# Gate units in five places of a mixer chunk instead of seven, with three reorderings beside them

**Profiler page.** The page is one execution under the profiler, slowest core; times in us unless marked ns, Lnnn a source line. Parts: engine busy times, 40 slices in busy tenths (PEclk is TensorE's granted clock), DMA queues, the critical chain, the costliest instruction groups (busy, mean ns, idle before and its releaser), DMA issues.

```text
span 2976.7 us, 43575 instructions
## 1 busy us (share of the span) xinstructions
PE 2892.4 (97%) x16354; PEld 2763.6 (93%) x16354; DVE 1770.2 (59%) x2548; ACT 1371.9 (46%) x2367; POOL 659.2 (22%) x939
## 2 busy tenths in 40 slices
PE   8999989999999988999999999999999999999997
PEld 7888779989988978999999999999999999999997
DVE  4222246766767646655477655776557765577654
ACT  3222234544555444455365454554545545455443
POOL 2111011111111121122123221232212322134222
PEclk9999989999999988999999999999999999999998
DMA  5343256555655453443534544345443454334433
GB/s 165 125 135 103 88 161 200 183 149 184 227 177 161 129 193 97 165 126 113 160 112 140 154 147 154 112 141 154 147 152 114 140 154 148 118 118 123 129 120 79
DMA packets 248307, 423.92 MB, mean 142 GB/s; under 512 B 38882, under 2 KB 162210, under 8 KB 248098
## 3 DMA queue, kind: packets, MB, share of 16 engines
q1 hardware_dynamic: 245986, 421.00, 45.8%
q10 hardware_dynamic: 2112, 0.13, 0.0%
HBM read 356.31 MB, written 65.77 MB: 142 GB/s over the span
## 4 chain that ended last, share of the span: by engine, by line
PE 61%; ACT 1%; DVE 1%; DMA 1%; issue 1%; POOL 0%; SPq 0%; DVEq 0%; POOLq 0%; ACTq 0%
PE f_ps L1901 41%; PE f_ps L1906 20%; DMA f_sgi<-gate_rows 0%; PE f_st L1913 0%; DVE f_rinv L2119 0%; DMA both_high<-gate_rows 0%; DMA both_high<-in_w_out 0%; ACT f_wh L1963 0%; DVE f_ml L2114 0%; DVE both_low L2123 0%; ACT f_hh L1989 0%; ACT f_mh L1993 0%; ACT L1972 0%; ACT both_high L1982 0%; SPq L1836 0%
## 5 line engine op out<-in xcount | busy, mean ns | idle before, releaser
L2098 DVE TENSOR_TENSOR f_wl<-both_high,f_wh 128x1024 fp32r<-128x1024 f32 (+2 forms) x460 | 541.4, 1177 | 139.7 <-ACT f_wh L1963 134.0
L1901 PE MATMUL f_ps<-f_xh,f_wh 128*128 128x416 f32 x1760 | 618.9, 352 | 3.3 <-DVE f_xl L2132 3.2
L1901 PE MATMUL f_ps<-f_xl,f_wh 128*128 128x416 f32 x1760 | 619.2, 352 | 0.0
L1963 ACT ACTIVATE f_wh<-both_high 128x1024 fp32r<-128x1024 f32 (+2 forms) x460 | 442.1, 964 | 279.6 <-PE f_ps L1906 271.3
L1906 PE MATMUL f_ps<-f_xh,f_wl 128*128 128x416 f32 x1760 | 367.9, 351 | 0.0
L1901 PEld LDWEIGHTS f_ps<-f_xh,f_wh 128*128 128x128 f32 x1760 | 330.3, 188 | 11.4 <-DVE f_xl L2132 4.2
L1901 PEld LDWEIGHTS f_ps<-f_xl,f_wh 128*128 128x128 f32 x1760 | 331.4, 188 | 3.9 <-issue 0.6
L1906 PEld LDWEIGHTS f_ps<-f_xh,f_wl 128*128 128x128 f32 x1760 | 329.9, 188 | 2.3
L2151 DVE SCALAR_TENSOR_TENSOR both_high<-both_high,f_taps 128x416 f32<-128x416 f32 (+2 forms) x264 | 154.3, 598 | 296.6 <-ACT both_high L2015 296.4
L1901 PE MATMUL f_ps<-f_gh,f_wh 128*128 128x416 f32 x880 | 310.9, 353 | 5.9 <-issue 5.9
L1901 PE MATMUL f_ps<-f_gl,f_wh 128*128 128x416 f32 x880 | 310.4, 353 | 0.0
(11 more groups left out here) (298 smaller groups left out, 5082.5 us busy)
## 6 DMA issues: line engine op xcount, KB each, us to landing
both_high<-in_w_up SPq DMA_DIRECT2D x220, 512.0 KB, 3.7
both_high<-in_w_dn SPq DMA_DIRECT2D x120, 384.0 KB, 3.1
both_low<-in_w_gate SPq DMA_DIRECT2D x80, 512.0 KB, 4.3
both_high<-in_w_br SPq DMA_DIRECT2D x40, 512.0 KB, 3.9
both_high<-in_w_out SPq DMA_DIRECT2D x40, 512.0 KB, 3.6
gate_rows<-gsgo SPq DMA_DIRECT2D x98, 208.0 KB, 3.1
f_sgi<-gate_rows SPq DMA_DIRECT2D x52, 208.0 KB, 4.0
proj_rows<-both_high SPq DMA_DIRECT2D x12, 900.0 KB, 4.5
```

The costliest lines, as they stand in the source:

```text
L1901: pe.matmul(ps[n][:, 0:TB], wh[s][:, (col + k) * P:(col + k) * P + P], x[:, k0 + k, :], start=(k == 0 and x is xhi), stop=False)
L1963: act.activation(wh[v % WS][:, 0:w], raw[s][:, 0:w], ACT.Copy).then_inc(ev("w_hi"), 1)
L2098: dve.tensor_tensor(wl[n][:, 0:w], raw[s][:, 0:w], wh[n][:, 0:w].bitcast(F32), ALU.subtract).then_inc(ev("w_lo"), 1)
```

**Starting point.**

- median of the runs: 2975.91 us
- profiled execution: 2978.47 us, span 2976.7 us, granted clock 0.985
- PE busy over the span: 2892.4 us (97%)
- DVE, ACT, POOL busy: 1770.2, 1371.9, 659.2 us
- stretch 512 to 548 us (chunk n = 3): PE busy 34.90 of 36.00, PEclk 1.00
- stretch 660 to 697 us (most of chunk n = 7): PE busy 35.16 of 37.00, PEclk 0.91
- stretch 733 to 770 us: PE busy 36.76 of 37.00, PEclk 1.00
- stretch 916 to 952 us (chunk n = 14): PE busy 33.78 of 36.00, PEclk 1.00

**Reference program.**

```python
proj = rmsnorm(x, g_mix) @ w_in                       # q, k, v, output gate mo, gates, aq, ak, av, gt
# mLSTM, in chunks of 128 positions
s   = (qs @ k.T) * exp(dmat - m)
num = iscale * (qs @ C0) + s @ v
den = iscale * (qs @ n0) + sum(s)
h   = num / max(|den|, exp(-m))
C_new = decay * C0 + (w * k).T @ v
h_m = h * rsqrt(mean(h * h) + EPS) * g_mhead          # head norm
h_m = h_m * sigmoid(mo)
# sliding window attention, 8 heads, 128 queries against 256 keys
q, k = rope(aq), rope(ak)
p   = exp(scores - mx);  p = p / (sum(p) + exp(sink - mx))
h_a = p @ v
mixed = sigmoid(ga) * (h_m @ w_a) + sigmoid(gb) * (h_a @ w_b)
# then the output projection and the causal ConvFFN
```

**Change tried.** The halves of a chunk stand in five places (2, 2, 2, 3, 2) instead of seven (1, 3, 1, 1, 2, 1, 2). On TensorE the second transposition of probabilities follows the intra-chunk product directly, the second product with values and the state product stand together, and the transposes of the next chunk come ahead of the transpose of the normed heads. On VectorE the first probabilities are normalised ahead of the second scores, the rotation of the next chunk's queries moves up to stand ahead of the third place, and the state update moves behind the head norm. On GpSimd the next queries are summed ahead of the squares of the head norm. No operation is added or removed.

```diff
-SLOTS = (1, 3, 1, 1, 2, 1, 2)
+SLOTS = (2, 2, 2, 3, 2)
@@ tensor
             mix_pe_intra(pe, n, q)
+            mix_pe_ptr(pe, n, q, 1)
             units_pe(pe, n, 3)
-            mix_pe_ptr(pe, n, q, 1)
+            mix_pe_pv(pe, n, q, 1)
             mix_pe_cup(pe, n, q)
-            units_pe(pe, n, 4)
-            mix_pe_pv(pe, n, q, 1)
-            units_pe(pe, n, 5)
-            mix_pe_hm(pe, n, q)
             if n < N:
                 mix_pe_tr(pe, n + 1, 1 - q)
-            units_pe(pe, n, 6)
+            mix_pe_hm(pe, n, q)
+            units_pe(pe, n, 4)
@@ vector
             units_dve(dve, n, 0)
+            mix_dve_pn(dve, n, q, 0)
             mix_dve_sm(dve, n, q, 1)
-            mix_dve_pn(dve, n, q, 0)
             units_dve(dve, n, 1)
             mix_dve_inter(dve, n, q)
             mix_dve_pn(dve, n, q, 1)
+            if n < N:
+                rotate(dve, n + 1, 1 - q)
             units_dve(dve, n, 2)
             mix_dve_h(dve, n, q)
             units_dve(dve, n, 3)
-            if n < N:
-                rotate(dve, n + 1, 1 - q)
-            mix_dve_c(dve, n, q)
-            units_dve(dve, n, 4)
             mix_dve_h2(dve, n, q)
             if n < N:
                 mix_dve_mask(dve, n + 1, 1 - q)
             mix_dve_h3(dve, n, q)
-            units_dve(dve, n, 5)
+            mix_dve_c(dve, n, q)
             if n < N:
                 mix_dve_low(dve, n + 1, 1 - q)
...
-            units_dve(dve, n, 6)
+            units_dve(dve, n, 4)
@@ scalar
             mix_act_ha(act, n, q, 0)
+            mix_act_pt(act, n, q, 1)
             units_act(act, n, 3)
-            mix_act_pt(act, n, q, 1)
-            units_act(act, n, 4)
             mix_act_ha(act, n, q, 1)
-            units_act(act, n, 5)
+            if n < N:
+                mix_act_tr(act, n + 1, 1 - q)
             mix_act_hm(act, n, q)
             if n < N:
-                mix_act_tr(act, n + 1, 1 - q)
                 mix_act_decay(act, n + 1, 1 - q)
...
-            units_act(act, n, 6)
+            units_act(act, n, 4)
@@ gpsimd
-            mix_pool_h1(pool, n, q)
             if n < N:
                 pool_qk(pool, n + 1, 1 - q)
+            mix_pool_h1(pool, n, q)
             mix_pool_h2(pool, n, q)
```

**Forecast.** TensorE was taken to set the time in the chunk loop (470 to 1050 us), busy for all but about 2%, so only gaps could change. Terms 5 + 4 - 6 - 2 gave about 1 us saved: 2975 us, range 2965 to 2984.

**After the run.** New time over old: 1.006, so slower.

The changed kernel takes 2994.31 us (median of five runs, 2992.05 to 2998.13) against 2976.14 us for the kernel before in the same runs: a ratio of 1.006 with a 95% interval of 1.0045 to 1.0075. It is 18.2 us slower. The profiled execution, the slowest of the five, took 2998.13 us, span 2996.3 us; so its rows lie some 4 us above the median.

The account below looks back on a forecast made before the run.

Parts of the forecast that it names:

- the wait for the normed heads should go: TensorE's 3.2 us wait in the chunk loop goes, as the next chunk's transposes come first; 4 us saved with small waits.
- small waits: TensorE's small waits for probabilities may go too; 4 us saved together with the wait for the normed heads.
- odd chunks: Second scores and rotation in odd chunks also wait for a weight conversion on ScalarE; may cost another 2 us.
- The switches: TensorE switches between units and small steps: two fewer places in 16 chunks, 32 switches at 0.15 us each, 5 us saved.
- The changes of span: TensorE waits 3, 2, none and 6 us in chunks 3, 7, 10 and 14: 11 against 5.2, 6 us lost.
- The clock: TensorE's clock at the changes of span: as much again as before, within the 6 us lost.
- The stated other side: Merging saves its full 0.25 us per switch, VectorE keeps its lead at the changes of span, clock doesn't fall: 2965 us.

**Why the prediction was wrong.**

The forecast was 2975 us, no change, with a range of 2965 to 2984. The time was 2994.3 us.

**The main cause.** A place is a slot between the small steps of a chunk, which all engines fill with the same half units. The change puts the head norm on VectorE behind the low parts of a place that holds three half units. In even chunks the second of these low parts waits 3.68 us for a ScalarE conversion that can only follow TensorE's own progress in that place; behind it stand the square sum, the power on GpSimd and the normed heads, for which TensorE then waits 1.15 us in even chunks and 2.96 us in chunk 10. In the kernel before, the heads of an even chunk were ready 2.1 us before TensorE came for them. With the square sum and the mask moved ahead of these low parts, and nothing else changed, the kernel took 2978.5 us instead of 2994.3: 15.8 of the 18.2 us. Even chunks fell from 36.76 to 35.37 us, and the wait for the heads went from 11.0 us to none. A part of the fall may be the clock: in the profiles the chunk after the gating work (n = 13) went from 41.03 to 38.67 us with its wait unchanged and its granted clock at 1.00 instead of 0.92, and one profile of each kernel can't say whether the moved order brought that. The Trainium skill, "TensorE: Matmul & The Clock Gate", section "Architectural detail: the array is 16× 32×32, not 1× 128×128", says that the queues of ScalarE and VectorE are strictly first in, first out; the trace agrees, since the square sum starts at 651.04 us, right after the waiting low part, though GpSimd had finished its input by 647.11 us (645.15 + 1.96).

**The step that failed: "the wait for the normed heads should go".** The prediction took it as 3.2 us saved (4 us with small waits) because the next chunk's transposes now stand ahead of it on TensorE. These give it about 1.2 us (652.02 to 653.22 in chunk 6). It looked at the consumer's queue only. On the producer's queue the norm had stood behind a place with two halves; in even chunks the one low part there waits for nothing, in odd chunks it waits 1.58 us (chunk 5), and TensorE then waited 0.24 us for the heads. Now it stands behind the one place with three halves, which in even chunks has two low parts, the second of them with the wait of 3.68 us. The wait was 11.0 us instead of 0, and the time that hangs on it was 15.8 us.

**A second term sized too small: odd chunks.** The prediction gave 2 us to the low parts of odd chunks that wait for ScalarE. With the first place's low part moved behind the second scores the kernel took 2984.4 us: that order costs 10.0 us. In odd chunks that low part waits 2.9 us for its ScalarE conversion, which stands behind the exponentials, and all the softmax work stands behind it; the mechanism was seen, its size was not. In chunk 13, where VectorE was late already, this made TensorE wait 2.38 us and in chunk 3 it lengthened a wait that there was anyway.

**The switches: right, and a little larger.** The prediction estimated 5 us saved by merging small steps, 0.15 us for each of 32 switches. With both moves on VectorE made, plain even chunks take 35.38 us against 35.79 before; TensorE is busy for all of either, at a granted clock of 1.00, with the same instructions. So its order is worth 0.41 us a chunk, 0.2 us for each of two switches, an estimated 6.6 us over 16 chunks. TensorE's order is the same in the changed kernel, where the gain is more than paid away in the waits; that its reordered small steps have no part in it was not tested.

**The changes of span: the total near, in part by luck.** Foreseen were 3, 2, 0 and 6 us of waiting in chunks 3, 7, 10 and 14, 5.8 us more than before, and nothing more for the clock, so 6 us lost. Measured were 6.58, 1.43, 0 and 4.03 us: 12.0 against 11 foreseen, since an excess in chunk 3 offsets a shortfall in chunk 14. The prediction had the last and the first half of two spans in one place in chunks 3, 7 and 14; by the sizes they are so in 3, 7 and 10, while in chunk 14 one place ends with the one and the next begins with the other. In chunk 10 the low parts of the input came in time, but they and their ScalarE conversions stand ahead of the head norm there, and TensorE waited 2.96 us for the heads instead of 1.15. Chunks 3 and 14 became 7.7 and 4.6 us longer and chunk 7 5.5 us shorter, 6.8 us together, with a wait of 1.14 us for the heads in chunk 14 among them. Chunk 3 was worse than foreseen because the odd-chunk wait adds to the rotation there; with the low part moved its wait fell to 4.11 us.

**The clock: put at no change, and it changed.** The chunk rows show 3.5 us of full-speed time not granted before, all in chunk 7, and 11.9 us after, in chunks 3, 10, 13 and 14. With both moves on VectorE made it is 5.1 us, from granted clocks of 0.92 in chunk 3 (42.52 us) and 0.96 in chunk 14 (41.42 us), so in one profile of each kernel most of the increase goes with the two orders.

**Why the losses add up to more than 18 us.** The two orders on VectorE cost 22.4 us together (2971.9 us with both mended). Against them stand the merged steps, 6.6 us, and the waits for the heads that the kernel before had, 3.2 us; the changes of span take part of that back, and the kernel with both mended is 4.0 us faster than the kernel before. The three terms for switches, waits and changes of span summed to 3 us saved (5 + 4 - 6). How each loss divides between a wait and the half clock behind it was not separated.

**The stated other side.** The strongest way out was put on the fast side, 2965 us. The slow side, a chain through VectorE's queue in every even chunk, was not priced, though the diff has what it takes to see it: the head norm's place and the sizes (2, 2, 2, 3, 2).

**What to carry to other kernels.**

When independent work is interleaved by places on all engines alike, ask of each place what its helper on the other engines waits for: a low part that waits for TensorE's progress in the same place holds up everything behind it on its engine, as here for 3.68 us. Put the links of the chain that TensorE needs next ahead of such helpers, and count a place's halves at both parities. Check a merged or moved step first on the producer's queue, and only then on the consumer's.

**What the runs showed of the hardware.**

What follows a wait of TensorE is not always the same. In chunk 13 the same wait of 2.38 us for the same scores stands in two kernels. In the changed kernel the transposes behind it (start, us, engine, line, operation), in a chunk with a granted clock of 0.92:

```profile
898.70 1.94 PE L980 MATMUL p<-cst,sm 128*128 128x128 f32 x8 [2.38 <-DVE sm L1066]
```

In the kernel with the head norm's square sum moved, the same step, and the window of its chunk 13:

```profile
885.64 1.06 PE L980 MATMUL p<-cst,sm 128*128 128x128 f32 x8 [2.38 <-DVE sm L1066]
```

```profile
872.13:910.80 38.67, 36.09 (x253) 32.84 (x253) 26.22 (x47) 19.74 (x44) 6.53 (x7) 1.00 0.51 158
```

The eight transposes took 1.94 us in the one and 1.06 us in the other, and the chunk 41.03 us with the clock at 0.92 and 38.67 us with it at 1.00; some 0.3 us of that difference is the moved order, which shortens the plain odd chunks from 36.11 to 35.79 us. In the changed kernel the granted clock was 1.00 while TensorE was busy from 893.00 to 896.30 us, 0.91 over the wait from 896.30 to 898.70, and 0.50 from 898.70 to 900.70. So a wait of this length does not always bring a slow stretch. What TensorE did earlier differs as well: the changed kernel had a wait of 1.15 us in chunk 12, the other had none. Why the clock fell in the one and not in the other stays open.

The same wait can also cost differently: with the low part of the first place moved, alone or together with the square sum, chunk 3 waits 4.11 us; it took 41.16 us at a granted clock of 0.96 with that move alone and 42.52 us at 0.92 with both. When a slow stretch comes, the unit's matmuls start 0.35 us apart and not 0.19, as in chunk 10 of the changed kernel after its wait of 2.96 us:

```profile
806.37 0.55 PE L725 MATMUL pp<-gxh,gwl 128*128 128x416 f32 x1
806.72 0.55 PE L725 MATMUL pp<-gxh,gwh 128*128 128x416 f32 x1
...
809.89 0.35 PE L725 MATMUL pp<-gxl,gwh 128*128 128x416 f32 x1
810.08 0.35 PE L725 MATMUL pp<-gxh,gwl 128*128 128x416 f32 x1
```

These are the two levels of 1.2 and 2.4 GHz. The Trainium skill, "TensorE: Matmul & The Clock Gate", section "Wait — 56ns, not 53.3ns?", puts the distance of matmuls at their columns divided by 1.2 GHz at the lower clock; for 416 columns that is an estimate of 0.347 us, and the trace agrees with 0.35. The waits of 1.15 us in the plain even chunks were followed by no such stretch: chunk 6 has a granted clock of 1.00.
